# Weight ring, rounded weight halves and mixer halves 32 bytes higher in SBUF, the experts' stationary halves kept on multiples of 512 bytes

## The chip, the core and the metric

The kernel runs on one core of a Trainium2 chip. The metric is device time in microseconds (us) of one execution; 1398.63 us is the median of three executions of the kernel before.

## What is computed

A two-layer decoder trunk over 256 tokens of width 1024, all in float32. Each layer has a mixer (latent attention beside a short convolution) and a channel mixer: a dense SwiGLU of width 2816 in layer 0, and the two best of eight SwiGLU experts of width 3584 in layer 1. Cut to what matters here:

```python
def swiglu(h, wg, wu, wd):
    return (jax.nn.silu(h @ wg) * (h @ wu)) @ wd

def top2_moe(h, router_w, router_b, wg, wu, wd):
    ...
    for e in range(N_EXPERTS):
        out = out + combine[:, e:e + 1] * swiglu(t, wg[e], wu[e], wd[e])
    return out.reshape(b, s, d)
```

## The kernel before, in words

**Three products for one.** The large matmuls run in the rounded type fp32r. To keep float32 accuracy, each float32 operand is split into a rounded half ("hi") and the rounded rest ("lo"), and the helper `three` (lines 2115 to 2117) adds three products in PSUM: x_lo by hi, x_hi by lo, x_hi by hi. In each, the x operand is the stationary one (loaded into the array by a weight load) and the other is the moving one (streamed through). In the trace a row `ps<-w_hi,h_lo` names the moving tile first and the stationary one second, and the type is written f32 for both kinds.

**Weights.** A ring of seven slots of 16 KB a partition, `raw0` to `raw6`, is filled by DMAs that SyncE issues (an expert's slot is 2 MB). ScalarE rounds a unit of 1024 columns from the slot into a `w_hi` slot (four of them) or into `hx_lo0` or `e_hi5` (line 1063 in the experts, 886 in the mixer, where the target is `w_mix`); VectorE subtracts that from the slot and leaves the low half in the same memory, which then is called `low` (lines 1709, 1630, 1430). TensorE uses the unit, and its count `unit_used` lets ScalarE overwrite the rounded slot and SyncE refill the ring slot.

**The dense stage** (0.14 to 0.32 ms). `ff_rows` computes gate and up with the weights stationary, 128x128 at a time, and the tokens moving, 256 columns of `f_h_hi`, `f_h_lo`. `ff_down` has the hidden halves `f_hid_hi`, `f_hid_lo` stationary and 512 columns of weights moving. In the last step the hidden halves lie in the memory of `f_h_hi` and `f_h_lo` instead (`last_hi`, `last_lo`), since the rows no longer need it.

**The experts** (0.43 to 1.36 ms). Eight items (one an expert, 128 token slots) of seven steps; a step has 16 groups of three for gate and up (`rows`: stationary `h_hi`, `h_lo`, moving 512 columns of weights) and 8 groups of three for down (`down`: stationary `hid_hi`, `hid_lo`, moving 512 columns of weights), and a `turn` of four transposes (line 2503) between them. So 72 rounded matmuls a step, 4032 in all. SyncE fills the ring as slots come free.

**The mixer** (`channels`) has `w_mix` and `low` stationary and 256 columns of `hx_hi`, `hx_lo` moving. Other matmuls of the mixer are plain float32.

**Places.** A tile's place in SBUF follows from the order of the allocations and from their sizes; a tile is a range of bytes at the same place in every partition. Pads (tiles that nothing uses) move what follows. `wide` and `ff` are two layouts of the same memory, the dense stage's and the experts'. The slices that matmuls take begin at whole multiples of 512 bytes from the start of their tile. Starts in bytes, of the kernel before and after the change, and what is left modulo 512:

| tile | role | before | after | mod 512 |
|---|---|---|---|---|
| raw0, low0 (and the other six, 16384 apart) | weights, low half | 2048 | 2080 | 0, then 32 |
| w_hi | rounded half | 186368 | 186400 | 0, then 32 |
| hx_lo0, e_hi5 | rounded half | 174080, 120832 | 174112, 120864 | 0, then 32 |
| h_hi, h_lo | experts, stationary | 202752, 210944 | 203264, 211456 | 0, 0 |
| hid_hi, hid_lo | experts, stationary | 221184, 223232 | 221696, 223744 | 0, 0 |
| f_h_hi, f_h_lo | dense, moving | 202784, 210976 | 202816, 211008 | 32, then 64 |
| f_hid_hi, f_hid_lo | dense, stationary | 221696, 223744 | the same | 0, 0 |
| hx_hi0, hx_hi1 | mixer, moving | 153600, 169984 | 153632, 170016 | 0, then 32 |
| w_mix | mixer, stationary | 200160 | 200160 | 480, 480 |
| cq_t | mixer, plain float32 | 190944 | 190944 | 480, 480 |

Of the kernel before, what the change touches and what calls it, by code (L numbers as in the profile page):

```python
# [28 lines left out]
P = 128  # L29
D = 1024  # L30
KC = D // P
# [22 lines left out]

RING = 7
SLOT = 4096
RING_PAD = 200
HALF_PAD = 136
UNIT = 1024
SRING = 4  # L60
ERING = 6
# [66 lines left out]
def trunk(nc, a, out):  # L128
    with ExitStack() as ctx:
        def sb(name, shape, dt=F32, stack=ctx):  # L130
            return stack.enter_context(nc.sbuf_tensor(name, shape, dt))
# [9 lines left out]

        ring_pad = sb("ring_pad", [P, RING_PAD])
        x_row_i = [sb(f"x_row_i{k}", [P, 1], I32) for k in range(3)]
# [25 lines left out]
        hx_hi1 = sb("hx_hi1", [P, KC // 2, T], F32R)  # L169
        hx_lo0 = sb("hx_lo0", [P, KC // 2, T], F32R)  # L170
        ident = sb("ident", [P, P])
        sb("c_pad", [P, KC])
        ones = sb("ones", [P, P])
        causal = sb("causal", [P, P])
        before = sb("before", [P, P])
# [115 lines left out]
        ff = ExitStack()  # L291
        sb("half_pad", [P, HALF_PAD], stack=ff)
        w_hi = sb("w_hi", [P, SRING, UNIT], F32R, ff)
        wide = ExitStack()
# [1 line left out]
        f_h_hi = sb("f_h_hi", [P, KC, T], F32R, wide)  # L296
        f_h_lo = sb("f_h_lo", [P, KC, T], F32R, wide)
        f_sil = sb("f_sil", [P, 512], stack=wide)
        sb("f_hid_pad", [P, 120], stack=wide)
        f_hid_hi = sb("f_hid_hi", [P, 512], F32R, wide)  # L300
        f_hid_lo = sb("f_hid_lo", [P, 512], F32R, wide)
        wide.close()
        h_hi = sb("h_hi", [P, KC, T], F32R, ff)
        h_lo = sb("h_lo", [P, KC, T], F32R, ff)
        sil = sb("sil", [P, 512], stack=ff)
# [2295 lines left out]
```

How the kernel before makes its waits and increments, by code:

```python
        def wait_load(eng, name):  # L504
            eng.wait_ge(slot_full[place_of[name]], full_at[name])
# [54 lines left out]
        @block.sync  # L561
# [20 lines left out]
            load_x(1)  # L582
            load_part(4, 0)
            for n in EARLY_AT[2:4]:
                for q in range(4):
                    load_part(n, q)
            for n in HALVED:
                load_part(n, 1)
            for n in range(RING, len(loads)):
                if n >= RING:
                    s, value = loads[n - RING][2]
                    sp.wait_ge(s, value)
                for q in range(len(loads[n][1])):
                    load_part(n, q)
            def expert_loads(i, e, first, store):
                for m, (kind, j) in enumerate(e_loads):
                    if store and m == RING:
                        sp.wait_ge(y_ready, 2 * i)
                        sp.dma_start(y_rows.rearrange("(e p) d -> e p d", p=P)[bass.ds(e - 1, 1), :, :].rearrange("a p d -> p (a d)"),
                                     y_out[:, :]).then_inc(rows_stored, 16)
                    if first and m < RING:
                        s, value = loads[L0 + m - RING][2]
                        sp.wait_ge(s, value)
                    else:
                        sp.wait_ge(unit_used, i * E_UNITS + (FF_UNITS + 4 * (m - RING + 1)))
# [11 lines left out]
            with sp.Fori(1, E) as e:  # L619
                expert_loads(e, e, False, True)
            sp.wait_ge(plan_ready, 1)
            n_items = sp.value_load(plan_i[0:1, 0:1], min_val=E, max_val=ITEMS)
```

## Time and profile before

| | |
|---|---|
| median of three executions | 1398.63 us (1397.47 to 1398.94) |
| the profiled execution | 1398.62 us, of which the span from first to last instruction is 1396.9 us |
| TensorE busy | 1375.9 us, 98% of the span |
| VectorE, ScalarE busy | 1243.3 us (89%), 1020.6 us (73%) |
| mean granted TensorE clock | 0.996 of full speed |
| HBM | 348 GB/s over the span |

A matmul's busy time in these views goes from its start to the end of its results, 0.39 us for 512 columns, and overlaps the next one's. The time that it costs is the distance from its start to the start of the next.

### The profile page before, as it was taken

How to read it: one execution, taken by the hardware profiler on the slowest of the kernel's cores; microseconds unless marked ns; L12 is line 12 of the kernel's file. 1: busy time of each engine (PE TensorE's matmuls, PEld its weight loads, DVE VectorE, ACT ScalarE, POOL GpSimd, SP SyncE). 2: the span in 40 equal slices, each digit the busy share in tenths (PEclk: the TensorE clock that was granted, in tenths of full speed). 3: DMA queues.
4: the chain of work that ended last, by engine and by line, in shares of the span. 5: the costliest groups of instructions: out<-in, count | busy, mean ns of one | idle time of the engine just before them, and what ended most of it. 6: DMA issues, size and time to landing. Idle time of an engine off the chain costs nothing.

```text
span 1396.9 us, 20076 instructions
## 1 busy us (share of the span) xinstructions
PE 1375.9 (98%) x6962; PEld 1138.2 (81%) x6962; DVE 1243.3 (89%) x1351; ACT 1020.6 (73%) x1300; POOL 82.8 (6%) x156
## 2 busy tenths in 40 slices
PE   8999999999999999999999999999999999999996
PEld 5866999997967888888888888888888888888885
DVE  7796888877999988999998898989889899999998
ACT  3464444454567888888888888888898888888884
POOL 1000000000015730000000000000000000001000
PEclk9999999999999999999999999999999999999998
DMA  9997797976765999999999999999999999999970
GB/s 369 406 404 282 286 366 294 366 279 250 262 251 202 406 414 382 388 377 378 386 377 381 375 386 376 374 392 375 379 383 384 372 360 397 366 379 391 413 300 33
DMA packets 206038, 486.92 MB, mean 349 GB/s; under 512 B 6003, under 2 KB 30739, under 8 KB 205983
## 3 DMA queue, kind: packets, MB, share of 16 engines
q1 hardware_dynamic: 200272, 470.30, 89.3%
q10 hardware_dynamic: 3550, 8.03, 1.5%
q0 software_dynamic: 2160, 7.87, 1.4%
q8 instruction: 32, 0.52, 0.1%
q14 instruction: 24, 0.19, 0.0%
HBM read 475.70 MB, written 10.49 MB: 348 GB/s over the span
## 4 chain that ended last, share of the span: by engine, by line
PE 92%; DVE 4%; ACT 1%; DMA 1%; issue 1%; ACTq 0%; POOL 0%; SPq 0%; DVEq 0%
PE ps L2115 27%; PE ps L2117 27%; PE ps L2116 27%; PE ps L2311 2%; PE ps L2135 2%; PE ps L2503 2%; PE ps L2327 1%; PE ps L2263 1%; DVE ada_acc L1305 1%; DMA raw<-in_w_ada_dram 1%; DVE cv L1519 0%; PE ps L2451 0%; PE ps L2043 0%; ACTq L962 0%; PE ps L2041 0%
## 5 line engine op out<-in xcount | busy, mean ns | idle before, releaser
L1709 DVE TENSOR_TENSOR low<-raw,w_hi 128x1024 fp32r<-128x1024 f32 x448 | 530.9, 1222 | 26.1 <-ACT w_hi L1063 17.6
L1063 ACT ACTIVATE w_hi<-raw 128x1024 fp32r<-128x1024 f32 x448 | 470.6, 1062 | 83.8 <-PE ps L2117 78.7
L2116 PE MATMUL ps<-low,h_hi 128*128 128x512 f32 x896 | 348.8, 389 | 0.0
L2115 PE MATMUL ps<-w_hi,h_lo 128*128 128x512 f32 x672 | 266.5, 397 | 0.7 <-DVE low L1709 0.7
L2117 PE MATMUL ps<-w_hi,h_hi 128*128 128x512 f32 x672 | 262.2, 390 | 0.0
L2116 PEld LDWEIGHTS ps<-low,h_hi 128*128 128x128 f32 x896 | 168.4, 188 | 33.8
L2116 PE MATMUL ps<-low,hid_hi 128*128 128x512 f32 x448 | 174.4, 389 | 0.0
L1709 DVE TENSOR_TENSOR low<-raw,e_hi 128x1024 fp32r<-128x1024 f32 x112 | 137.0, 1223 | 19.5 <-ACT e_hi L1063 19.4
L2117 PEld LDWEIGHTS ps<-w_hi,h_hi 128*128 128x128 f32 x672 | 126.1, 188 | 27.1
L2115 PEld LDWEIGHTS ps<-w_hi,h_lo 128*128 128x128 f32 x672 | 126.2, 188 | 25.8 <-DVE low L1709 1.1
L1709 DVE TENSOR_TENSOR low<-raw,hx_lo 128x1024 fp32r<-128x1024 f32 x112 | 136.9, 1222 | 3.7
L1063 ACT ACTIVATE hx_lo<-raw 128x1024 fp32r<-128x1024 f32 x112 | 118.8, 1061 | 26.4 <-PE ps L2117 26.3
L1063 ACT ACTIVATE e_hi<-raw 128x1024 fp32r<-128x1024 f32 x112 | 119.0, 1062 | 10.0 <-PE ps L2117 10.0
L1305 DVE SCALAR_TENSOR_TENSOR ada_acc<-raw,c_act,ada_acc 128x1024 f32<-128x1024 f32 x90 | 115.1, 1280 | 3.5 <-DMA raw<-in_w_ada_dram 1.5
L2116 PEld LDWEIGHTS ps<-low,hid_hi 128*128 128x128 f32 x448 | 84.1, 188 | 17.1
L2115 PE MATMUL ps<-f_h_hi,low 128*128 128x256 f32 x320 | 91.5, 286 | 0.0
L2116 PE MATMUL ps<-f_h_lo,w_hi 128*128 128x256 f32 x320 | 89.3, 279 | 0.0
L2117 PE MATMUL ps<-f_h_hi,w_hi 128*128 128x256 f32 x320 | 89.3, 279 | 0.0
L2115 PE MATMUL ps<-w_hi,hid_lo 128*128 128x512 f32 x224 | 87.9, 392 | 0.0
L2117 PE MATMUL ps<-w_hi,hid_hi 128*128 128x512 f32 x224 | 87.2, 389 | 0.0
L2116 PEld LDWEIGHTS ps<-f_h_lo,w_hi 128*128 128x128 f32 x320 | 60.2, 188 | 1.1 <-issue 1.0
L2115 PEld LDWEIGHTS ps<-f_h_hi,low 128*128 128x128 f32 x320 | 60.2, 188 | 1.1 <-issue 1.0
(457 smaller groups left out, 2323.1 us busy)
## 6 DMA issues: line engine op xcount, KB each, us to landing
raw<-in_moe_w_gate_dram SPq DMA_DIRECT2D x56, 2048.0 KB, 9.6
raw<-in_moe_w_up_dram SPq DMA_DIRECT2D x56, 2048.0 KB, 9.9
raw<-in_moe_w_down_dram SPq DMA_DIRECT2D x56, 2048.0 KB, 9.4
raw<-in_w_ada_dram SPq DMA_DIRECT2D x20, 2048.0 KB, 12.0
raw<-in_ffn_w_gate_dram SPq DMA_DIRECT2D x11, 1024.0 KB, 8.2
raw<-in_ffn_w_up_dram SPq DMA_DIRECT2D x11, 1024.0 KB, 10.7
raw<-in_ffn_w_down_dram SPq DMA_DIRECT2D x11, 1024.0 KB, 7.1
raw<-in_w_ada_dram SPq DMA_DIRECT2D x16, 512.0 KB, 10.2
```

The lines of the kernel that those rows point to most:

```text
L1063: act.activation(e_hi[k % ERING], raw[moe_slot(m)][:, (k % 4) * UNIT:(k % 4 + 1) * UNIT], ACT.Copy).then_inc(unit_hi, 1)
L1305: ins = dve.scalar_tensor_tensor(acc, w[:, c, :], col, acc, ALU.mult, ALU.add)
L1709: dve.tensor_tensor(low[moe_slot(m)][:, part], raw[moe_slot(m)][:, part], e_hi[k % ERING].bitcast(F32), ALU.subtract).then_inc(unit_lo, 1)
L2115: pe.matmul(o, x_lo, hi, start=first, stop=False, skip_group_check=True)
L2116: pe.matmul(o, x_hi, lo, start=False, stop=False, skip_group_check=True)
L2117: return pe.matmul(o, x_hi, hi, start=False, stop=last, skip_group_check=True)
L2135: m = pe.matmul(ps[:, 4 + t, 0:ZA], h_t[:, c, t * P:(t + 1) * P], wa[:, c, :], start=(c == 0), stop=(c == KC - 1))
L2263: m = pe.matmul(ps[:, bank, :], cv_t[:, c, tok], oc[:, c, cols], start=(c == 0), stop=(c == CC - 1))
L2311: m = pe.matmul(ps[:, (4, 2)[t] + half, :], a_t[:, c, t * P:(t + 1) * P], oa[:, c, half * 512:(half + 1) * 512], start=(c == 0), stop=(c = ...
L2327: m = pe.matmul(ps[:, what, f * T + t * P:f * T + (t + 1) * P], w[:, c, f * P:(f + 1) * P], h_t[:, c, t * P:(t + 1) * P], start=(c == 0), ...
L2503: m = pe.transpose(ps[:, 2, f * P:(f + 1) * P], hid[:, f, :], ident[:, :])
```

## The change

Only pads change, so only places do: every engine has the same instructions in the same order, on the same tiles. The ring and all that follows it up to `ident` goes up by 32 bytes, and `c_pad` (32 bytes) is dropped, so that what follows `ident` stays. `half_pad` takes `w_hi` and the dense stage's tiles up by 32 bytes; `f_hid_pad` gives these bytes back ahead of `f_hid_hi`. The experts' `h_hi` to `hid_lo` go up by 512 bytes, through `slot_pad`, and so stay on a multiple of 512.

```diff
-RING_PAD = 200
-HALF_PAD = 136
+RING_PAD = 208
+HALF_PAD = 144
...
         ident = sb("ident", [P, P])
-        sb("c_pad", [P, KC])
         ones = sb("ones", [P, P])
...
         f_sil = sb("f_sil", [P, 512], stack=wide)
-        sb("f_hid_pad", [P, 120], stack=wide)
+        sb("f_hid_pad", [P, 112], stack=wide)
         f_hid_hi = sb("f_hid_hi", [P, 512], F32R, wide)
...
         wide.close()
+        sb("slot_pad", [P, 120], stack=ff)
         h_hi = sb("h_hi", [P, KC, T], F32R, ff)
```

## Rows read from the trace of the kernel before

**Rows 1.** The page: busy time by engine, and the chain that ended last.
```profile
PE 1375.9 (98%) x6962; PEld 1138.2 (81%) x6962; DVE 1243.3 (89%) x1351; ACT 1020.6 (73%) x1300; POOL 82.8 (6%) x156
...
PE ps L2115 27%; PE ps L2117 27%; PE ps L2116 27%; PE ps L2311 2%; PE ps L2135 2%; PE ps L2503 2%; PE ps L2327 1%; PE ps L2263 1%; DVE ada_acc L1305 1%; DMA raw<-in_w_ada_dram 1%; DVE cv L1519 0%; PE ps L2451 0%; PE ps L2043 0%; ACTq L962 0%; PE ps L2041 0%
```

**Rows 2.** Groups by line of the second of the three, L2116 (busy us, mean ns).
```profile
L2116 PE MATMUL ps<-low,h_hi 128*128 128x512 f32 x896 | 348.8, 389 | 0.0
L2116 PE MATMUL ps<-low,hid_hi 128*128 128x512 f32 x448 | 174.4, 389 | 0.0
L2116 PE MATMUL ps<-f_h_lo,w_hi 128*128 128x256 f32 x320 | 89.3, 279 | 0.0
L2116 PE MATMUL ps<-hx_lo,w_mix 128*128 128x256 f32 x192 | 53.7, 280 | 0.0
L2116 PE MATMUL ps<-low,f_hid_hi 128*128 128x512 f32 x80 | 31.3, 391 | 0.0
```

**Rows 3.** Stretches of back-to-back matmuls, TensorE alone: length, busy us (instructions).
```profile
690.47:703.84 13.37, 13.37 (x60) 1.00 1.03 393
305.05:309.60 4.55, 4.55 (x41) 1.00 0.95 371
316.11:320.54 4.43, 4.43 (x20) 1.00 1.04 417
338.69:354.03 15.34, 15.34 (x131) 1.00 0.61 220
364.42:372.49 8.07, 8.07 (x71) 1.00 0.71 289
374.99:378.02 3.03, 3.03 (x15) 1.00 1.05 407
407.86:410.86 3.00, 3.00 (x8) 1.00 1.05 408
```

**Rows 4.** TensorE in order of time around a turn: start us, us.
```profile
704.08 0.60 PE L2503 MATMUL ps<-ident,h_t 128*128 128x128 f32 x4
704.43 0.48 PE L2115 MATMUL ps<-w_hi,h_lo 128*128 128x512 f32 x1
704.75 0.39 PE L2116 MATMUL ps<-low,h_hi 128*128 128x512 f32 x1
...
705.91 0.39 PE L2115 MATMUL ps<-w_hi,h_lo 128*128 128x512 f32 x1
```

**Rows 5.** Busy us of each engine by stretch, granted clock, DMA share, GB/s.
```profile
core 0: us, PE busy (x) PEld busy (x) DVE busy (x) ACT busy (x) POOL busy (x), PEclk, DMA share, GB/s
18.00:72.00 54.00, 53.74 (x358) 45.09 (x358) 43.62 (x60) 25.74 (x39) 0.00 (x0) 0.97 1.04 407
704.08:720.88 16.80, 16.80 (x78) 13.91 (x77) 15.46 (x15) 13.61 (x14) 0.00 (x0) 1.00 1.01 377
720.88:1360.00 639.12, 639.12 (x2911) 528.62 (x2910) 589.39 (x568) 540.33 (x597) 7.70 (x8) 1.00 1.00 378
```

**Rows 6.** Groups by line of VectorE and ScalarE (busy us, mean ns).
```profile
L1709 DVE TENSOR_TENSOR low<-raw,w_hi 128x1024 fp32r<-128x1024 f32 x448 | 530.9, 1222 | 26.1 <-ACT w_hi L1063 17.6 <-issue 0.3
...
L1430 DVE TENSOR_TENSOR low<-raw,w_mix 128x1024 fp32r<-128x1024 f32 x24 | 28.9, 1222 | 5.0 <-ACT w_mix L886 4.7
L1063 ACT ACTIVATE w_hi<-raw 128x1024 fp32r<-128x1024 f32 x448 | 470.6, 1062 | 83.8 <-PE ps L2117 78.7
L886 ACT ACTIVATE w_mix<-raw 128x1024 fp32r<-128x1024 f32 x24 | 24.7, 1054 | 10.5 <-PE ps L2117 9.0 <-DMA raw<-in_w_in_dram 1.5
```

**Rows 7.** Waits of SyncE's DMA queue: us in total, times, longest us.
```profile
SPq L616 <- PE ps L2117: 833.6, 163, 19.9
```

## The prediction

> **What bounds the kernel now.** The page comes first. TensorE is busy for 98% of the span, and the chain that ended last runs through the three lines of the helper `three` for 81% of it [rows 1]. So the time is a number of rounded matmuls times the distance from one start to the next. The groups by line give the numbers: 896 and 448 for one of the three products in the experts, so 3 x 1344 = 4032 with 512 columns; 80 for the dense down, so 240; 320 for the dense rows, so 960 with 256 columns; 192 in the mixer, so 576 [rows 2]. The last dense step has 24 more, and the convolution part of the mixer's output some 48.
>
> The distances come from stretches in which nothing interrupts TensorE. The count in a stretch includes what was still running at its start (one matmul of 512 columns, two of the rounded ones of 256), so those are taken off [rows 3]:
> - experts: 13.37 us for 59, 226.6 ns each;
> - dense rows: 4.55 us for 39, 116.7 ns;
> - last dense step: 4.43 us for 19, 233.2 ns;
> - mixer: 15.34 us for 129 (118.9 ns), and later 8.07 us for 69 (117.0 ns);
> - plain float32: 3.03 us for 14 of 256 columns (216 ns), 3.00 us for 7 of 512 (429 ns).
>
> Plain float32 takes 0.84 ns a column at either length. If a rounded column takes half of that (the estimate that I use), 512 columns are 214.5 ns and 256 are 108 ns, and the rest is an extra for each matmul: 12.1 ns in the experts, 18.7 in the last dense step, 8.7 in the dense rows, 10.9 and 9.0 in the mixer. The granted clock is 1.00 in all these stretches [rows 3], so it is not the cause.
>
> What differs is the place of the tiles. While one matmul streams, the next one's weights are loaded. Call lead the start of the moving tile minus that of the stationary one, modulo 512, by the table of places. Experts: lead 0. Dense rows: the moving tile is 32 above the stationary one, lead 32. Last dense step: 32 below, lead -32. Mixer: lead 32 (0 less 480) for the two products with `w_mix`, 0 for the one with `low`. In the same order the extra is 12.1, 8.7, 18.7. The mixer checks it: (2 x 8.7 + 12.1) / 3 = 9.8 ns, and 9.0 and 10.9 were read.
>
> **The change, part by part.** No instruction is added, removed or moved, and no wait; only the distances can change.
>
> *Experts, 4032 matmuls.* The moving tiles (`low` and all rounded halves) go up by 32, the stationary ones stay on multiples of 512: lead 0 becomes 32, which is the lead of the dense rows. No row here shows lead 32 with 512 columns. From above the nearest row with a lead of 32 bytes either way is the last dense step (18.7), from below the dense rows (8.7). I take 8.7, since it has the same sign of lead, and since the weight load is the same 128x128 in both, which I take for the cause of the extra. So 214.5 + 8.7 = 223.2 ns, 3.4 less, and 4032 x 3.4 = 13.7 us less.
>
> *Dense down, 240 matmuls.* `f_hid_hi` and `f_hid_lo` stay and the weights go up: also from lead 0 to 32, 240 x 3.4 = 0.8 us less. The last dense step keeps lead -32, the dense rows keep 32 (both tiles move): nothing. If the place itself counts and not the lead, the rows bound it at 3.4 x 960 = 3.3 us either way.
>
> *Mixer, 576 matmuls.* The pairs with `w_mix` go from lead 32 to 64, which no row shows; those with `low` stay at 0. Taken as lead 0, the extra goes from about 10 to 12.1, or 1.2 us more; if 64 is like 32, nothing. I take the middle, 0.6 us more. The 48 of the output convolution go to lead 32: 0.2 us less.
>
> *After each turn* the distances are longer for some matmuls: 1.16 us for five, 232 ns [rows 4]. That is 27 ns over the steady pace; with one for each of the 56 steps 1.5 us, which may go or double. I leave it.
>
> *VectorE and ScalarE* read and write moved tiles. The subtraction takes 1222 ns with `w_hi` at 0 and 1222 with `w_mix` at 480, the rounding 1062 and 1054 [rows 6]; place is nothing to them. They cover what TensorE gains: in a step VectorE works 15.46 of 16.80 us and ScalarE 13.61 [rows 5], and 72 x 3.4 ns shorten the step by 0.24 us, to 16.56. If that cover went, the next thing late would be `low`, for which L2115 waits.
>
> *DMA.* SyncE waits 833.6 us in 163 waits for TensorE to give a slot back [rows 7], so transfers wait for matmuls. The experts draw 377 to 378 GB/s; 1.5% faster asks for 383, and 407 were moved between 18 and 72 us [rows 5]. I cost it at nothing; it would bound only if the shift took more than 6% of that rate.
>
> Sum: -13.7 - 0.8 + 0.6 - 0.2 = -14.1 us. The profiled execution took 1398.62 us, the median of the runs is 1398.63, so 1384.5 us.
>
> **A rule beside it.** The last dense step runs at 233.2 ns and the experts at 226.6 [rows 3], with 512 columns, the same kinds of tiles, and a stationary tile 32 bytes off as the only difference that I see. The Trainium skill, "SBUF — State Buffer", section "Specifications (TRN2)", gives cachelines of 16 bytes, a penalty being paid at each cross to a new one; 32 bytes are two whole lines, so by it this change does nothing, and the time is 1398.6. This row speaks against it. The Trainium skill, "TensorE: Matmul & The Clock Gate", section "Back-to-back issue gap", gives N / 2.4 + 2.5 ns; its 216 ns for 512 columns would put the most that any place can return at 4032 x 10.8 = 44 us, an estimate from that page.
>
> **Rivals.**
> 1. *Columns and starts, not lead.* The rows fit a second reading as well. Say the extra is 12.1 ns for 512 columns and so 6.0 for 256, plus a price for a tile that does not start on a multiple of 64 bytes: moving 8.7 - 6.0 = 2.7, stationary 18.7 - 12.1 = 6.6. The mixer then gives 6.0 + 2/3 x 6.6 = 10.4, also between 9.0 and 10.9. By it every moving tile of the experts now starts badly: (4032 + 240 + 48) x 2.7 = 11.7 us more. In the dense rows the stationary weights start badly in place of the moving tokens, 3.9 x 960 = 3.7 more; in the mixer all do, 15.3 against 10.0, 3.1 more. Together 18.5, or 1417 us. It decides if the extra grows with columns; for it speaks that plain float32 grows so too, against it that the same weight load runs under both lengths.
> 2. *32 above is like 32 below.* If places count modulo 64, lead 32 is lead -32, and 512 columns at that lead are the row of the last dense step: 6.6 x 4272 = 28.2 us more, 1427 us. For it speaks that this is the only row of 512 columns off lead 0; against it that 256 columns at the same lead have an extra of 8.7 and not 18.7.
> 3. *It does nothing.* The plain float32 matmuls with `cq_t` moving from 480 take 216 ns for 256 columns, half of the 429 ns for 512 of those with both tiles at 0, to 1% [rows 3]: place is nothing to them. If the last dense step is slow for another cause, the pace stays and the time is 1398.6 us.
> 4. *More than forecast.* With the extra near zero, 4272 x 12.1 = 51.7 us less, 1347 us; TensorE would then be faster than VectorE's 15.46 us a step leave room for in full, and no row comes near it.
> 5. *Transfers.* Writes at 32 bytes past a multiple of 512 take over 6% of the rate, SyncE's wait goes and the experts wait for `raw`; no row shows such a write. Each further per cent is some 9 us of the 930 us of the experts.
>
> **How the numbers follow.** Forecast 0.45, rival 1 0.18, rival 2 0.12, rival 3 0.17, rival 4 0.05, rival 5 0.03. About 0.2% (2.8 us) is what a measurement of this kernel can tell from no change. Faster is 0.45 + 0.05 = 0.50, the same 0.17, slower 0.18 + 0.12 + 0.03 = 0.33. The forecast's own range is 1380 to 1390 (the bounds on dense rows, mixer and turns). Cases of both signs hold most of the chance, so the range reaches from there over rival 3 to rival 1 with the same width above: 1380 to 1423, which leaves out 0.12 + 0.05 + 0.03 = 0.20.
>
> **What would show it.** In the profile after: 59 matmuls in a stretch of the experts at 223 ns (right), 229 (rival 1), 233 (rival 2), 226.6 (rival 3); dense rows at 116.7, or 120.6 by rival 1; the mixer between 117 and 120; 1222 and 1062 ns for VectorE and ScalarE; SyncE still waiting for TensorE. The forecast is wrong if the weight load is not what makes the extra, or if 512 columns find another steady pattern than 256 at the same lead.

## The result: 26 us slower, and the profile after

The median of four executions is 1424.6 us (1423.74 to 1425.1), against 1398.79 us (1397.47 to 1401.03) for four of the kernel before on the same chip: 1.0182 times, with an interval of 1.017 to 1.0194. The prediction was 1384.5, with a range of 1380 to 1423; the sign was wrong, and the time lies outside the range. The profiled execution took 1423.74 us with a span of 1422.0, which is 25.1 us more than the span before.

The page after: busy time by engine, and the chain that ended last. They answer to [rows 1].
```profile
PE 1399.4 (98%) x6962; PEld 1137.6 (80%) x6962; DVE 1248.1 (88%) x1351; ACT 1020.4 (72%) x1300; POOL 78.7 (6%) x156
...
PE ps L2115 27%; PE ps L2117 27%; PE ps L2116 27%; PE ps L2311 2%; PE ps L2503 2%; DMA raw<-in_w_ada_dram 2%; PE ps L2135 1%; PE ps L2327 1%; PE ps L2263 1%; DVE ada_acc L1305 1%; DVE low L1430 1%; PE ps L2072 0%; PE ps L2451 0%; PE ps L2043 0%; PE ps L2041 0%
```
The same instructions, the same bound, 98% again and the same three lines: no new wait has come in. The wait that grew most is the one for the first weights, `raw<-in_w_ada_dram`, from 1% to 2%, ahead of the dense stage. Otherwise TensorE simply takes longer for the same work.

Where in time this happens is read from the instructions of L2116: count, shortest/median/longest ns, then start of the first and of the last in us. The kernel before:
```profile
L2116 PE MATMUL ps<-low,h_hi x896: 387/389/397, 432.8 to 1370.7; 128*128 128x512 f32 x180
L2116 PE MATMUL ps<-low,hid_hi x448: 387/389/397, 456.0 to 1382.0; 128*128 128x512 f32 x150
L2116 PE MATMUL ps<-f_h_lo,w_hi x320: 277/279/282, 142.4 to 309.5; 128*128 128x256 f32 x160
```
The kernel after:
```profile
L2116 PE MATMUL ps<-low,h_hi x896: 389/394/398, 435.4 to 1395.4; 128*128 128x512 f32 x180
L2116 PE MATMUL ps<-low,hid_hi x448: 389/396/398, 459.0 to 1407.0; 128*128 128x512 f32 x150
L2116 PE MATMUL ps<-f_h_lo,w_hi x320: 277/280/282, 143.6 to 311.9; 128*128 128x256 f32 x160
```
From the first `h_hi` to the last `hid_hi` the experts took 1382.0 - 432.8 = 949.2 us, and now 1407.0 - 435.4 = 971.6: 22.4 of the 25.1 us. Up to the dense stage 1.2 us are lost (142.4 to 143.6), between there and the experts 1.4, behind the experts 0.1.

Stretches of back-to-back matmuls after, TensorE alone (columns as in [rows 3]): experts, dense rows, last dense step, mixer.
```profile
699.66:712.73 13.07, 13.07 (x57) 1.00 1.00 379
254.03:258.47 4.44, 4.44 (x41) 1.00 1.05 380
318.23:322.67 4.44, 4.44 (x21) 1.00 1.04 403
341.38:355.52 14.14, 14.14 (x123) 1.00 0.58 216
```
The stretches run from one start to another, and hold 56, 38, 19 and 120 distances (the count in brackets includes what touches an end). So the experts are at 233.4 ns where they were at 226.6 [rows 3]; the dense rows at 116.8 (116.7 before), the last dense step at 233.7 (233.2), the mixer at 117.8 (118.9 and 117.0). The granted clock is 1.00 in all of them, as before. Over all of the experts' distances that nothing interrupts, the mean is 227.3 ns before and 233.2 after; for the 240 of the dense down 228.1 and 232.8.

After a turn (start us, us), the rows that answer to [rows 4]:
```profile
712.96 0.60 PE L2503 MATMUL ps<-ident,h_t 128*128 128x128 f32 x4
713.32 0.48 PE L2115 MATMUL ps<-w_hi,h_lo 128*128 128x512 f32 x1
713.63 0.39 PE L2116 MATMUL ps<-low,h_hi 128*128 128x512 f32 x1
...
714.79 0.39 PE L2115 MATMUL ps<-w_hi,h_lo 128*128 128x512 f32 x1
```
Five distances take 1.16 us, exactly as before: right after a turn both kernels run at 232 ns. Before, TensorE then settled to a better pace; after, it does not. It is part of why the stage lost 22.4 us and not 4032 x 6.7 = 27: by the means over all distances it would be 4032 x 5.9 = 24, and the interruptions came out about 1 us shorter.

Busy us of each engine by stretch after, first the early stage, then one step of the experts, as in [rows 5]:
```profile
18.00:72.00 54.00, 53.69 (x371) 45.61 (x370) 44.03 (x62) 25.18 (x39) 0.00 (x0) 1.00 1.04 395
705.57:722.90 17.33, 17.33 (x78) 13.99 (x77) 15.61 (x15) 13.70 (x15) 0.00 (x0) 1.00 0.99 368
```
VectorE and ScalarE by line, and SyncE's longest waits, as in [rows 6, 7]:
```profile
L1709 DVE TENSOR_TENSOR low<-raw,w_hi 128x1024 fp32r<-128x1024 f32 x448 | 532.7, 1220 | 33.3 <-ACT w_hi L1063 32.9
L1063 ACT ACTIVATE w_hi<-raw 128x1024 fp32r<-128x1024 f32 x448 | 470.9, 1061 | 97.4 <-PE ps L2117 96.2
```
```profile
SPq L616 <- PE ps L2117: 858.7, 163, 20.0
```
A step is 17.33 us instead of 16.80. VectorE's and ScalarE's instructions cost what they did (1220 and 1061 ns against 1222 and 1062), ScalarE only waits longer for TensorE, and SyncE waits 25 us more for it: transfers are not what bounds the experts. In the early stage, though, the same DMA share moves 395 GB/s instead of 407.

### The profile page after: what moved, and what is told of

Its sections match the earlier page's. It is cut to its first block, busy times and chain, and to the rows that moved or that the text cites. A ratio compares the mean times of both kernels' runs of the same rounds, so it can differ in the third digit from the quotient of the medians.

```text
span 1422.0 us, 20076 instructions
## 1 busy us (share of the span) xinstructions
PE 1399.4 (98%) x6962; PEld 1137.6 (80%) x6962; DVE 1248.1 (88%) x1351; ACT 1020.4 (72%) x1300; POOL 78.7 (6%) x156
## 4 chain that ended last, share of the span: by engine, by line
PE 92%; DVE 5%; DMA 2%; issue 1%; ACT 0%; SPq 0%; POOL 0%; DVEq 0%; ACTq 0%
PE ps L2115 27%; PE ps L2117 27%; PE ps L2116 27%; PE ps L2311 2%; PE ps L2503 2%; DMA raw<-in_w_ada_dram 2%; PE ps L2135 1%; PE ps L2327 1%; PE ps L2263 1%; DVE ada_acc L1305 1%; DVE low L1430 1%; PE ps L2072 0%; PE ps L2451 0%; PE ps L2043 0%; PE ps L2041 0%
## 5 line engine op out<-in xcount | busy, mean ns | idle before, releaser
L1709 DVE TENSOR_TENSOR low<-raw,w_hi 128x1024 fp32r<-128x1024 f32 x448 | 532.7, 1220 | 33.3 <-ACT w_hi L1063 32.9
L1063 ACT ACTIVATE w_hi<-raw 128x1024 fp32r<-128x1024 f32 x448 | 470.9, 1061 | 97.4 <-PE ps L2117 96.2
L2116 PE MATMUL ps<-low,h_hi 128*128 128x512 f32 x896 | 353.8, 395 | 0.0
L2115 PE MATMUL ps<-w_hi,h_lo 128*128 128x512 f32 x672 | 269.8, 401 | 0.5 <-DVE low L1709 0.5
L2117 PE MATMUL ps<-w_hi,h_hi 128*128 128x512 f32 x672 | 265.4, 395 | 0.0
L2116 PEld LDWEIGHTS ps<-low,h_hi 128*128 128x128 f32 x896 | 168.2, 188 | 38.6
L2116 PE MATMUL ps<-low,hid_hi 128*128 128x512 f32 x448 | 177.0, 395 | 0.0
L1709 DVE TENSOR_TENSOR low<-raw,hx_lo 128x1024 fp32r<-128x1024 f32 x112 | 136.7, 1220 | 6.2 <-ACT hx_lo L1063 6.2
L1063 ACT ACTIVATE hx_lo<-raw 128x1024 fp32r<-128x1024 f32 x112 | 118.7, 1060 | 30.8 <-PE ps L2117 30.8
L1063 ACT ACTIVATE e_hi<-raw 128x1024 fp32r<-128x1024 f32 x112 | 119.0, 1062 | 11.4 <-PE ps L2117 11.4
L2116 PEld LDWEIGHTS ps<-low,hid_hi 128*128 128x128 f32 x448 | 84.0, 188 | 19.8
L2116 PE MATMUL ps<-f_h_lo,w_hi 128*128 128x256 f32 x320 | 89.4, 279 | 0.0
L2116 PEld LDWEIGHTS ps<-f_h_lo,w_hi 128*128 128x128 f32 x320 | 60.2, 188 | 1.1 <-issue 1.0
```

Of the source, the lines that this page charges most:

```text
L1063: act.activation(e_hi[k % ERING], raw[moe_slot(m)][:, (k % 4) * UNIT:(k % 4 + 1) * UNIT], ACT.Copy).then_inc(unit_hi, 1)
L1709: dve.tensor_tensor(low[moe_slot(m)][:, part], raw[moe_slot(m)][:, part], e_hi[k % ERING].bitcast(F32), ALU.subtract).then_inc(unit_lo, 1)
L2115: pe.matmul(o, x_lo, hi, start=first, stop=False, skip_group_check=True)
L2116: pe.matmul(o, x_hi, lo, start=False, stop=False, skip_group_check=True)
L2117: return pe.matmul(o, x_hi, hi, start=False, stop=last, skip_group_check=True)
```

## The experiments

Each kernel is the one before or the one after with a few pads changed, or with a stretch of test matmuls added. Of the pad experiments, stretches with the same counts are shown for each: 38 distances of the dense rows, 33 of the experts' rows, 21 of the experts' down. Where one execution was timed, the time is that of the profiled one.

**1. Everything up.** The change, and the experts' and the dense stage's own tiles 32 bytes up as well: in the experts and the dense stage every tile starts at 32 modulo 512, so the lead is 0 there.
```diff
 (the change, and)
-        sb("wide_pad", [P, 8], stack=wide)
-        sb("f_hid_pad", [P, 112], stack=wide)
-        sb("slot_pad", [P, 120], stack=ff)
```


> The change, with the experts' and the dense stage's stationary halves moved up by 32 bytes as well: moving and stationary tiles all start 32 past a multiple of 512, so the lead is 0 for 512 columns again, and 0 for the 256 columns of the dense rows too. Lead theory (only the distance of the moving start from the stationary start counts, modulo 64): experts at 226.7 ns, time about 1399 us. Start theory (each tile that does not start on a multiple of 64 bytes costs 6.6 ns by itself, as the moving one alone did after the change and the stationary one alone in the last dense step): 226.6 + 13.2 = 239.8 ns, about 1452 us. Moving theory (only the moving start counts): 233.2, about 1425 us. For 256 columns at lead 0 the reading by columns expects less than 116.7 ns, the forecast's reading 120.1.

1403.65 us (six runs) against 1398.25 (nine): 1.0034, 1.0022 to 1.0047. Stretches of dense rows and experts' rows:
```profile
250.11:254.67 4.56, 4.56 (x41) 1.00 1.03 407
795.47:802.95 7.48, 7.48 (x35) 1.00 1.01 366
```
The experts are back at 226.7 ns (7.48 / 33, and the same in the down) though every tile is off its multiple of 512. So a start at 32 is free for 512 columns, and the difference between the two starts is what counts: the lead. The dense rows, whose lead has gone from 32 to 0, are slower, 120.0 ns for 116.7, 960 x 3.3 = 3.2 us; about 2 us more go in the early stage (experiment 6). At lead 0 the experts' extra does carry over to 256 columns: the text above expected 120.1 by that.

**2. Leads of -64 and -128.** From the kernel before: `h_hi`, `h_lo` start at 64, `hid_hi`, `hid_lo` at 128, while the weights stay at 0; the dense rows come to lead 0.
```diff
-        sb("wide_pad", [P, 8], stack=wide)
-        sb("f_hid_pad", [P, 120], stack=wide)
+        sb("f_hid_pad", [P, 16], stack=wide)
...
+        sb("slot_pad", [P, 16], stack=ff)
...
+        sb("hid_pad", [P, 16], stack=ff)
```


> The kernel before with its ring in its old place; the experts' gate and up have the stationary tile at 64 past a multiple of 512, down at 128, the dense down at 64, and the dense rows have both tiles at 0. Lead theory modulo 64: 226.7 ns for all 512-column groups, time about 1399 us. Lead theory modulo 512 (the size of a stationary tile, so that 64 and 128 are as good or bad as any): other values, between 223 and 236 ns. Start theory: 226.7. Dense rows with lead 0: under 116.7 ns if the extra grows with columns, 120.1 if it is the experts' extra carried over.

One run, 1424.25 us.
```profile
254.82:259.37 4.55, 4.55 (x40) 1.00 1.06 389
802.65:810.35 7.70, 7.70 (x35) 1.00 1.01 342
703.16:708.04 4.88, 4.88 (x22) 1.00 0.97 339
```
The experts' rows take 233.2 ns at lead -64 and down 232.4 at -128; the dense rows 119.8 at lead 0, as in experiment 1. So places do not count modulo 64, the reason that rival 2 gave (it expects 226.7 here), and weights on their old place are no protection.

**3. Leads of 256 and 32, ring in its old place.** From the kernel before: the rows' stationary tiles start at 256, the down's at 480.
```diff
+        sb("slot_pad", [P, 64], stack=ff)
...
+        sb("hid_pad", [P, 56], stack=ff)
```
(and the dense stage's `wide_pad` 16 and `f_hid_pad` 104 columns wide, for lead 64 in its rows and 32 in its down)

> The kernel before with its ring in its old place; the experts' gate and up have the stationary tile at 256, down at 480 (so the moving tile is 32 above it, the lead of the change, with the moving tile where it was), the dense down at 480, and the dense rows have the moving tile at 64 and the stationary at 0. Lead theory modulo 64: gate and up 226.7 ns, down and dense down 233.2, dense rows as at lead 0; time about 1399 + 1344 x 0.0066 + 240 x 0.0066 = 1409 us. If the new place of the ring (DMA, VectorE, ScalarE) were the cause of the loss and not the lead: 226.7 throughout and 1399 us.

One run, 1406.72 us.
```profile
251.73:256.21 4.48, 4.48 (x41) 1.00 1.05 393
793.83:801.31 7.48, 7.48 (x35) 1.00 1.03 362
695.58:700.48 4.90, 4.90 (x22) 1.00 1.03 387
```
In one kernel the rows run at 226.7 ns (lead 256) and the down at 233.3 (lead 32). With the ring where it was, lead 32 alone makes the loss; and 256 is as good as 0. The dense rows take 117.9 ns at lead 64, which is neither the 116.7 of lead 32 nor the 120.0 of lead 0.

**4. Leads of 96 and 160**, in the same manner (rows 96, down 160, dense rows 96).

> The kernel before with its ring in its old place; the experts' gate and up have a lead of 96, down of 160, the dense rows of 96, the dense down of -32. Lead theory modulo 64: all are odd multiples of 32, so 233.2 ns for all 512-column groups and 116.7 for the dense rows, time about 1399 + 4272 x 0.0066 = 1427 us. A theory of 128 or 512 bytes as the period: at least one of the values 96, 160 and -32 differs from 233.2, since 32 and -32 already read 233.2 and 160 is 32 modulo 128 while 96 is -32.

One run, 1426.62 us; experts' rows, down:
```profile
803.53:811.23 7.70, 7.70 (x35) 1.00 1.02 362
703.75:708.66 4.91, 4.91 (x22) 1.00 0.96 341
```
233.3 and 233.8 ns, no better than 32; the mean of the dense rows is 119.9 there. The time is the 1427 us that the theory modulo 64 expected, but not by its reason: experiment 2 speaks against it, and so do the dense rows, for which it expected 116.7.

**5. Only the rounded halves up.** The kernel after with ring and mixer halves put back: of the experts' moving tiles only `w_hi` has lead 32, `low`, `hx_lo` and `e_hi` have 0.
```diff
-RING_PAD = 208
+RING_PAD = 200
...
+        sb("c_pad", [P, KC])
```


> A part of the change alone: the rounded halves w_hi (and the dense stage's tiles) 32 bytes higher, the ring, hx_lo0, e_hi5 and the mixer's halves in their old places, the experts' stationary halves on multiples of 512. In the experts, 4 of 6 rounded units and no low half then have lead 32. If each matmul pays by its own lead: 4/6 x 2/3 = 44% of 4032 + 240 at 6.6 ns more, 12.5 us, about 1411 us. If one matmul at lead 32 disturbs the steady pattern of its neighbours too: nearer to 28 us, 1427. If the ring were the cause: 1399.

1413.06 us (four runs): 1.0105, 1.009 to 1.0121. Two stretches of one step's rows: first groups whose moving tiles are `w_hi`, `low`, `w_hi`, then groups with `hx_lo` or `e_hi` in place of `w_hi`:
```profile
795.65:800.08 4.43, 4.43 (x20) 1.00 1.04 377
800.31:803.03 2.72, 2.72 (x13) 1.00 1.00 340
```
19 distances at 233.2 ns, then 12 at 226.7. In the first, a third of the matmuls (`low`) has lead 0 and takes 232 ns all the same, between neighbours of 233 and 235; in the second nothing is lost. `w_hi` is the moving tile of 1792 of the 4032, 44%, but its groups of three are 896 of 1344, 67%. The mean of the experts is 230.7 ns, 58% of the way from 227.3 (before) to 233.2 (after), between the two. By the stretch shown, the pace belongs to the stream and not to each matmul by its own lead. The time alone would not tell this: it rose by 14.2 us, near the 12.5 that the text above expected if each matmul paid for itself.

**6. The whole ring up, by 32 and by 64.** Two kernels, in which every tile behind the ring moves alike and all leads are those of before.
```diff
-RING_PAD = 200
+RING_PAD = 208
```
(216 in the other)

> The kernel before with every tile of SBUF 32 bytes higher (RING_PAD alone), so that every lead is as before. If the lead alone sets TensorE's distances: 226.7 ns in the experts, 116.7 in the dense rows, 118 in the mixer, as before. If the slower first 60 us of the two kernels with the ring 32 bytes higher (394 GB/s from 30 to 60 us, against 411 before) come from the place of the ring: some 2 us more than before, 1400 to 1401 us; if they are chance, no difference.

> The kernel before with every tile of SBUF 64 bytes higher, all leads as before. The distances of the matmuls stay. If transfers into the ring lose by any start off a multiple of 512: 394 GB/s from 30 to 60 us as with 32, and about 1400.7 us; if a multiple of 64 is enough: 411 GB/s and 1398.8 us.

Up by 32: 1400.75 us (eleven runs), 1.0016 (1.0007 to 1.0025); by 64: 1400.4 (eleven runs), 1.0011 (1.0002 to 1.002). Of the kernel up by 32, dense rows and experts' rows, then the early stage with all engines:
```profile
253.84:258.28 4.44, 4.44 (x41) 1.00 1.05 385
792.34:799.82 7.48, 7.48 (x35) 1.00 1.02 353
```
```profile
18.00:72.00 54.00, 53.01 (x364) 44.99 (x365) 44.47 (x61) 26.09 (x39) 0.00 (x0) 1.00 1.04 395
```
The early stage with the ring 64 bytes up, and then with the ring in its old place (experiment 3):
```profile
18.00:72.00 54.00, 53.29 (x368) 45.27 (x367) 44.68 (x63) 26.05 (x39) 0.00 (x0) 1.00 1.04 395
```
```profile
18.00:72.00 54.00, 53.87 (x368) 45.76 (x369) 45.33 (x62) 25.92 (x39) 0.00 (x0) 1.00 1.04 413
```
All distances are those of before, 116.8 and 226.7 ns. What is left is the transfers: 395 GB/s from 18 to 72 us in all four kernels with the ring 32 or 64 bytes off its place, 404 to 413 in all nine with it in place. The dense rows begin at 144.2 and 144.6 us here (143.6 and 144.4 in the change and experiment 1), and between 140.5 and 143.0 in those nine; from there on these two kernels keep the times of the kernel before. So the 1 to 2 us are lost in the early stage, with the slower transfers; that they are the cause is argued from this. By the Trainium skill, "DMA: Bandwidth & Descriptors", section "How a descriptor splits into AXI transactions", a descriptor that does not start on a multiple of 256 bytes begins its first transaction at the multiple below, which costs further beats. That is told of bytes that are fetched, and here the side that is written moved; the direction agrees, and no run here separates this from another cause.

**7. A scan of leads.** An added stretch after the dense stage, whose results are used nowhere: 40 matmuls for each lead, stationary slices out of one `w_hi` slot by turns, moving slices out of two others, PSUM rewritten each time. The rest computes as before.
```diff
+            def scan(cols, lead, n):
+                for k in range(n):
+                    x = (k % 2) * 512 + (128 - lead) % 128
+                    y = w_hi[:, 1 + k % 2, 0:cols]
+                    pe.matmul(ps[:, 2, 0:cols], w_hi[:, 0, x:x + 128], y, start=True, stop=True)
```
(`lead` here in columns of 4 bytes)

> The kernel before with a block of extra rounded matmuls after the dense stage (results unused): for 22 leads from 0 to 496 bytes, 40 matmuls of 512 columns each, then the same with 256 columns; stationary slices from one rounded slot, moving from two others. Adds some 300 us. If the lead modulo 512 sets the distance: 226.7 ns at 0 and 256, about 233 at 32, 96, 160, 384, 448 and 480 for 512 columns; 120.0 at 0 and 96, 116.7 at 32, 117.4 at 64 for 256 columns, as in the kernels so far. If what the rest of the kernel does beside it counts too, the same leads give other numbers here. The leads not yet seen (4 to 24, 48, 64, 128, 192, 224, 288 to 352) show whether any place is better than 0 for 512 columns.

Some of the blocks (start us, us for all 40): 512 columns at lead 0, 32 and 256, then 256 columns at 0, 32 and 448.
```profile
319.67 9.24 PE L2409 MATMUL ps<-w_hi 128*128 128x512 f32 x40
...
366.85 9.57 PE L2409 MATMUL ps<-w_hi 128*128 128x512 f32 x40
...
443.04 9.33 PE L2409 MATMUL ps<-w_hi 128*128 128x512 f32 x40
...
528.76 5.04 PE L2409 MATMUL ps<-w_hi 128*128 128x256 f32 x40
...
553.67 4.92 PE L2409 MATMUL ps<-w_hi 128*128 128x256 f32 x40
...
622.79 4.80 PE L2409 MATMUL ps<-w_hi 128*128 128x256 f32 x40
```
A block starts with some longer distances (all but the first, which had nothing ahead of it), so the mean of its last 31 is taken, from the starts in the trace:

| lead, bytes | 0 | 4 | 8 | 16 | 32 | 48 | 64 | 96 | 128 | 160 | 192 | 256 | 448 | 480 |
|---|---|---|---|---|---|---|---|---|---|---|---|---|---|---|
| 512 columns, ns | 226.7 | 233.3 | 233.3 | 228.3 | 233.3 | 231.8 | 228.9 | 233.3 | 232.2 | 234.3 | 233.3 | 226.7 | 233.3 | 233.4 |
| 256 columns, ns | 119.9 | 119.9 | 117.8 | 120.1 | 116.8 | 116.7 | 117.8 | 120.2 | 118.7 | 117.3 | 113.3 | 120.0 | 113.4 | 118.4 |

The eight leads of the scan that are not in the table read 231.1 to 234.3 ns for 512 columns and 116.7 to 120.2 for 256. Places 256 bytes apart agree, but for 64 and 320 with 512 columns (228.9 and 233.4). With next to nothing of the kernel beside them (of the 200 us from 320 us on VectorE was busy for 5.4 and ScalarE for 0.3, and transfers moved 20 GB/s), the matmuls give the same numbers as in it: 226.7 and 233.3 with 512 columns, 119.9 and 116.8 with 256. Here is the failed step in four cells: lead 32 is better than lead 0 for 256 columns by 3.1 ns, and worse by 6.6 for 512. For 512 columns none of the 22 leads beats 0 (the kernel before) and 256.

**8. Width of the load, and columns.** The same block at leads 0, 32 and 256, with stationary slices of 128, 64 and 32 columns, then with 128 and fewer moving columns (`x:x + wide`, `ps[0:wide, ...]`). Its results are not used either.

> The kernel before with a block of extra rounded matmuls after the dense stage (results unused): at leads 0, 32 and 256, 40 matmuls each of 512 columns with a stationary tile of 128, 64 and 32 columns, then of 448, 384, 320, 256 and 128 columns with 128 stationary ones. If the weight load under the streaming matmul makes the extra, it shrinks with the stationary tile: at lead 32 from 18.7 ns towards 5 at 32 columns, and the leads draw together. If the moving tile alone makes it, the width of the stationary tile is nothing. Over the number of columns: if the extra is a fixed amount for each load, the distance falls by 26.7 ns for each 64 columns less at every lead; if lead 32 is bad with 512 columns and good with 256, it has to fall by more somewhere between.

At lead 0: loads of 128 and of 64 with 512 moving, then 128 with 256 moving; the last three rows are lead 32 in the same order (start us, us for all 40).
```profile
321.39 9.24 PE L2409 MATMUL ps<-w_hi 128*128 128x512 f32 x40
...
330.61 9.40 PE L2409 MATMUL ps<-w_hi 128*64 128x512 f32 x40
...
371.00 5.04 PE L2409 MATMUL ps<-w_hi 128*128 128x256 f32 x40
...
380.71 9.58 PE L2409 MATMUL ps<-w_hi 128*128 128x512 f32 x40
...
390.26 9.42 PE L2409 MATMUL ps<-w_hi 128*64 128x512 f32 x40
...
430.77 4.92 PE L2409 MATMUL ps<-w_hi 128*128 128x256 f32 x40
```
Means of the last 31, ns; the third row is what lead 0 and the fourth what lead 32 leave over 0.4167 ns a column, which is the difference between 256 and 512 columns at lead 0, (226.7 - 120.0) / 256:

| | 512, load 128 | 512, load 64 | 512, load 32 | 448 | 384 | 320 | 256 |
|---|---|---|---|---|---|---|---|
| lead 0 | 226.7 | 230.0 | 231.8 | 202.8 | 173.4 | 146.7 | 120.0 |
| lead 32 | 233.3 | 230.8 | 233.2 | 204.4 | 173.3 | 146.7 | 116.7 |
| extra at lead 0 | 13.3 | | | 16.1 | 13.4 | 13.4 | 13.3 |
| extra at lead 32 | 20.0 | | | 17.7 | 13.3 | 13.4 | 10.0 |

Lead 256 is within 0.3 ns of lead 0 throughout. At lead 0 the extra is about the same per matmul for all counts but 448; at lead 32 it grows from 10 to 20 ns with the columns. With 128 columns, not in the table, all three leads read 111.7 ns, so there the lead is nothing. A load a quarter as wide does not make the extra smaller. But the width is not without effect: the two leads are 6.6 ns apart with a load of 128 columns, and 0.9 and 1.4 with 64 and 32, mainly because lead 0 became slower.

**9. What in the block makes it.** At 512 columns, leads 0 and 32, four blocks each: as above; one stationary slice for all; one moving slice for all; two PSUM banks by turns. Then 256 columns at leads 0, 32 and 192 (results unused).

> The kernel before with a block of extra rounded matmuls after the dense stage (results unused), 40 of each kind: 512 columns at leads 0 and 32, 256 columns at leads 0, 32 and 192, each as before, then with one and the same stationary slice, with one and the same moving slice, and with the results into two PSUM banks in turn; then 256 columns at leads 176 to 208 in finer steps, and 432 to 464. If the two reads of SBUF (the streaming one and the next weight load) set the distance by their lead: the three variants leave 226.7 and 233.3, 120.0, 116.7 and 113.3 as they are. If writing the same bank again makes the extra, two banks in turn take it away at every lead (towards 214.5 and 108). If a load of weights that are already there is left out, the same stationary slice takes it away.

512 columns at lead 0, first and last of the four; at lead 32, first and last; then 256 columns at lead 192, first and last:
```profile
319.89 9.24 PE L2409 MATMUL ps<-w_hi 128*128 128x512 f32 x40
...
347.74 9.34 PE L2409 MATMUL ps<-w_hi 128*128 128x512 f32 x40
...
357.06 9.57 PE L2409 MATMUL ps<-w_hi 128*128 128x512 f32 x40
...
385.71 9.57 PE L2409 MATMUL ps<-w_hi 128*128 128x512 f32 x40
...
434.89 4.96 PE L2409 MATMUL ps<-w_hi 128*128 128x256 f32 x40
...
449.39 4.80 PE L2409 MATMUL ps<-w_hi 128*128 128x256 f32 x40
```
At 512 columns nothing changes anything: 226.7 four times, 233.3 four times. Neither a changing slice nor the rewritten PSUM bank is the cause. At lead 192 the first block settled at 117.8 ns and the other three at 113.3, and in the scan of experiment 7 it was the first form that had 113.3. One lead can have two steady paces. Ten more blocks of 256 columns, at leads from 176 to 208 and from 432 to 464 in steps of 4 to 16 bytes, read 117.7 to 119.3 ns, but for 113.4 at 448; so the better pace was seen at 192 and 448 alone.

**10. Dense rows at lead 448.** The best place of the scan for 256 columns, put into the kernel before.
```diff
-        sb("wide_pad", [P, 8], stack=wide)
+        sb("wide_pad", [P, 112], stack=wide)
...
-        sb("f_hid_pad", [P, 120], stack=wide)
+        sb("f_hid_pad", [P, 16], stack=wide)
```


> The kernel before with the dense stage's tokens f_h_hi and f_h_lo at 448 past a multiple of 512 in place of 32 (lead 448 for 256 columns, which the scan read at 113.3 ns against 116.7 at 32), all else in place. If the scan carries over: 960 x 3.35 ns = 3.2 us less, 1395.5 us, a ratio of 0.9977. If the dense stage waits for its weights (VectorE's low halves) once its matmuls are faster: less than that, down to nothing.

1397.08 us (eleven runs) against 1399.08 (21): 0.9989, 0.998 to 0.9998. Two stretches of 24 distances of the dense rows:
```profile
285.25:287.97 2.72, 2.72 (x26) 1.00 0.00 0
295.82:298.65 2.83, 2.83 (x27) 1.00 1.05 401
```
113.3 ns in the first, 117.9 in the second, and so throughout: of the 15 longer runs of dense rows eight had means of 113.4 to 113.6, and seven of 117.8 to 117.9. The mean is 115.9, 0.8 ns under that of before, or 960 x 0.8 = 0.8 us of the 3.3 that 113.3 everywhere would have given. This version beats both kernels, that of before by about 0.1%. Of that the dense stage accounts for about 0.9 us: in the profiled execution the dense rows also began 2.0 us earlier than in that of the kernel before, at 140.5 us, but that start varies from 141.1 to 143.0 among the other kernels with the ring in place.

## Why the prediction was wrong

*What bounds the kernel, and that place sets the distance: right.* TensorE at 98% and the three lines at 81%, unchanged; the time moved by the matmuls' distances.

*The lead, not the start: right.* Experiment 1 has every start of the experts at 32 and 226.7 ns, experiment 3 has the moving tiles where they were and 233.3 in the down. Rival 1, whose price was for starts, falls with this; its condition, that the extra grows with columns, held at lead 32 and not at lead 0.

*The failed step: "I take 8.7, since it has the same sign of lead, and since the weight load is the same 128x128 in both, which I take for the cause of the extra."* The extra of 256 columns was carried to 512. On the prediction's own scale (233.3 - 214.5) the extra at lead 32 is 18.8 for 512 columns, which is the 18.7 that it had as its bound from above. Two things in it were untested, and both are wrong: the extra is not one number for a lead (experiment 8: 10.0 to 20.0 at lead 32), and a smaller load does not shrink it as a cause would (20.0 at lead 32 with a load of 128 columns, 17.5 with 64, 19.9 with 32). The prediction named both as ways in which it would be wrong. The row to take was the other bound: it had 512 columns, as the experts do. Rows with the experts' length said 12.1 at lead 0 and 18.7 off it; the order "12.1, 8.7, 18.7" mixed two lengths, and within 256 columns there was no row at pure lead 0 to show that the ranking turns over. The mixer's check could not tell it: by the scan its products at lead 32 and 0 would be (2 x 116.7 + 120.0) / 3 = 117.8, in the middle of what was read, as was the prediction's own sum. That agreement was luck: in the trace of the kernel before the pairs with `w_mix` take 118.7 ns and those with `low` 117.2, the other way round from 116.7 at lead 32 and 120.0 at lead 0.

*Experts: -13.7 forecast, +22.4 measured. Dense down: -0.8 forecast, 240 x (232.8 - 228.1) = 1.1 us more.* Both are this one step.

*Dense rows: right* (mean 117.0 after 116.7, 0.3 us more), lead 32 kept; by rival 1 they would be at 120.6. *Last dense step: right*, lead kept. *Mixer: +0.6 forecast,* mean 118.2 before and 117.8 after, 0.2 us less; too small to matter. (`hx_lo1`, which the table of places leaves out, did not move, so a quarter of the pairs with `w_mix` kept lead 32.) *Output convolution: -0.2 forecast,* mean 230.9 before and 232.5 after, 0.1 us more; the rows of its `cv_lo` are 1032 bytes long, so its stationary tiles were not all at lead 0 before.

*VectorE and ScalarE: right*, 1220 and 1061 ns. *Cover and turns:* nothing became late, since TensorE became slower.

*DMA at nothing: a small miss.* The step said that it would bound only above 6% of the rate; the ring's new place took 2 to 4% in the early stage, where transfers are not hidden, and 1 to 2 us are lost there (experiment 6). In the experts it is hidden, as forecast.

*Rival 2* had the number (1427, 233 ns) with the wrong reason: 32 above is as bad as 32 below at 512 columns, but not because places count modulo 64 (experiment 2). By the prediction's reading of the Trainium skill, "SBUF — State Buffer", section "Specifications (TRN2)", 32 bytes being two whole lines of 16, nothing should happen; the trace disagrees, 233.4 ns against 226.6.

*What stays open:* why a lead costs what it costs. It is not the start of a tile by itself, a changing slice, the PSUM bank, the work of the other engines or the granted clock, and the width of the load changes the price without removing it. That the reads of the moving and the stationary tile get in each other's way is a guess that fits, and no run here looks into that.

## What to carry to other kernels

A price read at one matmul length is not to be carried to another, even with the same weight load: here the best places for 512 columns, leads 0 and 256, are among the worst for 256, and the best for 256 columns, 192 and 448, cost 512 columns 233.3 ns. For rounded matmuls with 512 moving columns and a load of 128x128 keep the moving and the stationary tile at the same place modulo 256 bytes, and when a pad moves one of them, move both. A block of 40 matmuls for each place, added to a kernel that runs anyway, gives the whole table in one run.

## What the hardware showed beyond that

- A difference of 4 bytes between the two tiles costs as much as one of 32: 233.3 ns for 512 columns, against 226.7.
- A stream has a pace as a whole. In experiment 5 matmuls at lead 0 between others at lead 32 took 232 ns and not 226.7; at lead 192 or 448 a stream of 256 columns settles at 113.3 or at 117.8 ns and stays there until it is interrupted.
- The distance at which 512 rounded columns settle was nowhere under 226.7 ns, at a granted clock of 1.00. The Trainium skill, "TensorE: Matmul & The Clock Gate", section "Back-to-back issue gap", gives about 216 for a matmul by itself, on which the prediction's 44 us rest, and about 131 for a sustained stream of loads and matmuls; no place tried here reached either.
- Narrower loads made 512 columns slower at lead 0: 226.7, 230.0 and 231.8 ns for 128, 64 and 32 stationary columns; at lead 32 it was 233.3, 230.8 and 233.2.
- Transfers into a ring that is 32 or 64 bytes off a multiple of 2048 ran at 395 GB/s from 18 to 72 us, and at 404 to 413 on it.
